# Differential attention's last units: the last head turned one step later, the output projection begun in half tiles, and the last map copies ahead of the exponentials

**Profiler page.** How to read it: one execution, slowest core, us unless ns; L and a number is a source line. 1 busy time by engine, 2 the same in 40 slices (tenths; PEclk the granted TensorE clock), 3 DMA queues, 4 the chain that set the end, 5 groups by cost and what they waited for, 6 DMA issues and landing times.

```text
span 1357.1 us, 19000 instructions
## 1 busy us (share of the span) xinstructions
PE 1338.7 (99%) x7327; PEld 1115.5 (82%) x7327; DVE 467.1 (34%) x937; ACT 493.9 (36%) x823; POOL 530.2 (39%) x421
## 2 busy tenths in 40 slices
PE   9999999999999999999999999999999999999997
PEld 7888877788888888888888888777898888888886
DVE  4364447771111111011645465554631111110105
ACT  3413266533222223211466565654333322222110
POOL 4422333234444444543343223223244444445440
PEclk9999999999999999999999999999999999999999
DMA  6301221314333332322233221212134333333321
GB/s 210 124 32 63 70 88 63 93 33 123 94 93 93 95 106 92 127 93 80 74 90 90 63 63 50 76 50 88 50 94 123 95 93 93 93 99 108 109 88 63
DMA packets 141417, 119.62 MB, mean 88 GB/s; under 512 B 5680, under 2 KB 120592, under 8 KB 141328
## 3 DMA queue, kind: packets, MB, share of 16 engines
q1 hardware_dynamic: 141088, 118.10, 27.9%
q10 hardware_dynamic: 240, 0.31, 0.1%
HBM read 116.20 MB, written 2.10 MB: 87 GB/s over the span
## 4 chain that ended last, share of the span: by engine, by line
PE 93%; DVE 3%; ACT 3%; issue 1%; DMA 0%; POOL 0%; SPq 0%; ACTq 0%; DVEq 0%
PE banks L535 28%; PE banks L537 27%; PE banks L536 27%; PE banks L930 2%; PE banks L1089 1%; PE banks L1054 1%; PE banks L615 1%; PE banks L1070 1%; PE banks L1004 1%; ACT w_hi L1247 1%; PE banks L948 1%; PE banks L991 0%; PE banks L1062 0%; DMA x_res<-in_x_dram 0%; DVE p_fox L1967 0%
## 5 line engine op out<-in xcount | busy, mean ns | idle before, releaser
L1200 POOL TENSOR_TENSOR w_lo<-w_raw,w_hi 128x512 fp32r<-128x512 f32 x417 | 530.0, 1299 | 795.5 <-ACT w_hi L1247 591.5
L535 PE MATMUL banks<-xT_lo,w_hi 128*128 128x512 f32 (+2 forms) x1024 | 383.7, 375 | 0.9 <-DVEq L1599 0.7
L537 PE MATMUL banks<-xT_hi,w_hi 128*128 128x512 f32 (+2 forms) x1024 | 380.0, 371 | 0.0
L536 PE MATMUL banks<-xT_hi,w_lo 128*128 128x512 f32 (+2 forms) x1024 | 379.8, 371 | 0.0
L1247 ACT ACTIVATE w_hi<-w_raw 128x2048 fp32r<-128x2048 f32 (+2 forms) x106 | 198.1, 1869 | 175.4 <-PE banks L537 145.4
L535 PEld LDWEIGHTS banks<-xT_lo,w_hi 128*128 128x128 f32 (+1 forms) x1024 | 191.5, 187 | 35.5 <-issue 3.3
L537 PEld LDWEIGHTS banks<-xT_hi,w_hi 128*128 128x128 f32 (+1 forms) x1024 | 191.4, 187 | 33.9
L536 PEld LDWEIGHTS banks<-xT_hi,w_lo 128*128 128x128 f32 (+1 forms) x1024 | 191.5, 187 | 32.5
L1869 DVE TENSOR_TENSOR banks<-silu_g,banks 128x512 f32<-128x512 f32 x44 | 30.6, 696 | 401.8 <-PE banks L537 401.8
L535 PE MATMUL banks<-w_lo,xT_hi 128*128 128x256 f32 (+1 forms) x480 | 157.9, 329 | 0.1
L537 PE MATMUL banks<-w_hi,xT_hi 128*128 128x256 f32 (+1 forms) x480 | 153.0, 319 | 0.0
(11 more groups left out here) (196 smaller groups left out, 1242.9 us busy)
## 6 DMA issues: line engine op xcount, KB each, us to landing
w_raw<-in_ffn_w_dram SPq DMA_DIRECT2D x92, 512.0 KB, 4.5
w_raw<-in_ffn_w_dram SPq DMA_DIRECT2D x20, 1024.0 KB, 4.9
w_raw<-in_fox_w_in_dram SPq DMA_DIRECT2D x16, 1024.0 KB, 5.8
w_raw<-in_even_w_in_dram SPq DMA_DIRECT2D x13, 1024.0 KB, 4.8
w_raw<-in_even_w_out_dram SPq DMA_DIRECT2D x4, 1024.0 KB, 5.0
w_raw<-in_fox_w_out_dram SPq DMA_DIRECT2D x4, 1024.0 KB, 4.9
x_res<-in_x_dram SPq DMA_DIRECT2D x4, 512.0 KB, 7.2
out_dram<-x_res SPq DMA_DIRECT2D x3, 512.0 KB, 2.6
```

The costliest lines, as they stand in the source:

```text
L535: mm(acc, l_hi, r_lo, start=first, stop=False)
L536: mm(acc, l_lo, r_hi, start=False, stop=False)
L537: return mm(acc, l_hi, r_hi, start=False, stop=final)
L1200: ins = nc.gpsimd.tensor_tensor(w_lo[c % RING][:, a:a + n], w_raw[c % RAW][:, a:a + n], w_hi[c % RING][:, a:a + n].bitcast(F32), ALU.subtract)
```

**Timings so far.**

- time, median of 3: 1358.43 us (1358.18 to 1358.62)
- time of the profiled execution: 1358.87 us
- its span: 1357.1 us
- TensorE (PE) busy: 1338.7 us, 99%
- VectorE (DVE) busy: 467.1 us, 34%
- ScalarE (ACT) busy: 493.9 us, 36%
- GpSimd (POOL) busy: 530.2 us, 39%
- granted TensorE clock: 0.999
- stage of the change: about 225 to 285 us
- advance of the chain of waits per 128x512 product there: 0.23 us

**Task.**

```python
o_a = _rms_norm(o_a, hgrn_g) * jax.nn.silu(heads_a(a_g).astype(F32))
...
def block(bi):
    ...
    s = jnp.einsum('bhcqd,bhckd->bhcqk', qb, k) * scale
    ...
    p = jax.nn.softmax(jnp.where(mask, s, MASK_VALUE), axis=-1)
    attn = p[:, :, 0] - lam * p[:, :, 1]
    return jnp.einsum('bhqk,bhkv->bhqv', attn, v)
...
o_b = _rms_norm(o_b, diff_g) * (1.0 - lam_init)
o = jnp.concatenate([o_a.reshape(Bsz, S, A_WIDTH), o_b.reshape(Bsz, S, B_WIDTH)], axis=-1)
return o.astype(x.dtype) @ w_out
```

**Change tried.** The turn of the last recurrent head moves from the end of step 12 to step 13, behind that step's scores. The recurrent part of the first output half is cut into eight half tiles of six products: one in step 13, two each in 14, 15 and 16, one in 17; a half tile waits only for the two heads that it reads, where before all four were waited for. On ScalarE the copies of the turned maps 10 to 13 (steps 12 to 15) go ahead of the exponentials of their step.

```diff
@@ TensorE
-            first_out = {0: token_chunk(chunk_at("out0"), "dve", o_hi_e, o_lo_e, 0, True, False,
-                                        places=(0, 1, 4, 5))}
+            def recurrent_out():
+
+                c, places = chunk_at("out0"), (0, 1, 4, 5)
+                weights_in(c)
+                for t in range(NT):
+                    key, tok = ("out0", "acc", t, c), slice(t * P, (t + 1) * P)
+                    open_bank(key, places[t], "dve")
+                    acc_bank[t] = uses[key]
+                    for k0 in (0, 2):
+                        pe.wait_ge(S["oe_hi"], k0 + 2)
+                        pe.wait_ge(S["oe_lo"], k0 + 2)
+                        for k in (k0, k0 + 1):
+                            ins = products(psum[places[t]][:, :], o_hi_e[:, k, tok], o_lo_e[:, k, tok],
+                                           hi(c, k * 512, 512), lo(c, k * 512, 512), k == 0, False)
+                        if t == NT - 1 and k0 == 2:
+                            used_alone(c, ins)
+                        yield
+
+            first_out = {0: recurrent_out()}
...
+                if s == N - 3:
+                    turn_gated(AH - 1)
+                    next(first_out[0])
                 if 2 <= s < N + 2:
                     u = s - 2
...
                 if s >= N - 2:
-                    if s == N - 2:
-                        pe.wait_ge(S["oe_hi"], AH)
-                        pe.wait_ge(S["oe_lo"], AH)
                     next(first_out[0])
+                    next(first_out[0], None)
                 if s >= 3:
                     diff_values(s - 3)
-                if gate_of(s, 1) is not None:
+                if gate_of(s, 1) is not None and gate_of(s, 1) < AH - 1:
                     turn_gated(gate_of(s, 1))
@@ ScalarE
+            def map_copy(u):
+
+                n = (u % NT + 1) * P
+                acc = full(("pT", u))
+                if u >= 2:
+                    bank, cnt, _ = uses[("diff", u - 2)]
+                    act.wait_ge(bank_full[bank], cnt)
+                release(fn(pT_diff[:, u % 2, 0:n], acc[:, 0:n], ACT.Copy), ("pT", u))
+                act.sem_inc(S["pT_done"], 1)
...
+                if N - 4 <= s < N:
+                    map_copy(s - 2)
                 if s < N:
                     i = s % NT
                     n = (i + 1) * P
...
-                if 2 <= s < N + 2:
-                    u = s - 2
-                    n = (u % NT + 1) * P
-                    acc = full(("pT", u))
-                    if u >= 2:
-                        bank, cnt, _ = uses[("diff", u - 2)]
-                        act.wait_ge(bank_full[bank], cnt)
-                    release(fn(pT_diff[:, u % 2, 0:n], acc[:, 0:n], ACT.Copy), ("pT", u))
-                    act.sem_inc(S["pT_done"], 1)
+                if 2 <= s < N - 4 or N <= s < N + 2:
+                    map_copy(s - 2)
```

**Effect.** The edit hardly moved the run time (+0.18%).

| | before | after |
|---|---|---|
| median time | 1358.67 us (17 runs, 1358.09 to 1360.71) | 1361.48 us (17 runs, 1359.82 to 1362.94) |
| ratio, 95% interval | | 1.0018 (1.0011 to 1.0024) |
| profiled execution, its span | 1358.87 us, 1357.1 us | 1359.97 us, 1358.2 us |
| PE busy | 1338.7 us | 1339.2 us |

The kernel became slower by 2.8 us, 0.18% by the ratio (0.21% by the two medians), so it stands at the 0.2% from which the change would be called slower; that it is slower at all is clear of the noise. It is outside the range of 1356.0 to 1358.7 us, and on the other side of the forecast. The profiled execution after is one of the three shortest of its 17, so its trace shows 1.1 us of the loss; where the rest is had to be found in other executions.

The account below looks back on a forecast made before the run. TensorE, busy 99% of the span, was taken to bound the kernel, with the stage's end set by the chain from last mixing to low weight parts. 1358.4 - 1.1 for the earlier table load gave 1357.3 us, range 1356.0 to 1358.7.

Parts of the forecast that it names:

- fills the place in which TensorE waited for the copy of map 11: Step 13: the half tile of six products, 1.4 us, takes up TensorE's wait behind ScalarE's copy of map 11.
- The prediction's strongest way to the slower side: Half tile before map 11's transposes delays copy, unit 14 scores, exponentials up to 1.4 us: about 1359.5 us; slower, chance 0.03.
- The expected gain of the early copies: Map 13's copy ahead of unit 15's exponentials: table load, then the chain ending the stage, about 1.1 us sooner.
- TensorE waits for the weights' low part: Before the second output half's first product, the rest of TensorE's lead becomes a wait of some 1.5 to 2 us.
- the ceiling of 3.1 us: From 225 to 262 us, TensorE's waits of 2.2, 0.5 and 0.4 us are all that can be won, 0.23%.

**Why the prediction was wrong.**

**The main cause.** The first early half tile, six products put ahead of everything else in step 13, accumulates in PSUM bank 0, and that bank still held the attention values of unit 9, which VectorE reads only at 236.64 to 236.99 us. TensorE runs in order, so it stood still for 3.04 us, until 237.20, with the transposes of map 11, the values of unit 10 and the scores of unit 14 behind it. Without that half tile, and with all else of the change, the kernel took 1357.12 us, 1.6 us less than before; with it 1361.48 us, 2.8 us more. Of the 4.4 us between the two, 2.75 us stand in the traces at full clock, from the values of unit 9 to the first product of the second output half, and the rest is a fall of TensorE's clock behind the wait. With only the PSUM banks of two token tiles exchanged, the wait fell from 3.04 to 1.72 us and the time to 1359.11 us.

**The step that failed.** The prediction said that the half tile "fills the place in which TensorE waited for the copy of map 11", 1.55 us in the kernel before. It counted the half tile's operands (weights and gated heads, both early enough) and not the place of its result. The place that it filled was not free: the gap stood after the scores of unit 14, at 237.48 to 239.02, and the half tile was put before the transposes of map 11, some 3 us earlier. TensorE's rows of the kernel before, the scores of unit 14 among them:

```profile
235.08 0.66 PE L1014 MATMUL banks<-ident,p_map 128*128 128x128 f32 x4
...
237.19 0.29 PE L1006 MATMUL banks<-diff_mask,ident_bf 128*128 128x128 bf16 x2
...
239.02 0.30 PE L1014 MATMUL banks<-ident,p_map 128*128 128x128 f32 x1 [1.55 <-ACT pT_diff L1382]
```

and the transposes of map 11 in the kernel after:

```profile
238.67 0.60 PE L1034 MATMUL banks<-ident,p_map 128*128 128x128 f32 x4
```

The half tile did not fill a gap there but opened one twice as long as the gap that it was to fill.

**The rival that was named.** The prediction's strongest way to the slower side was that the half tile delays map 11, the scores of unit 14 and the exponentials behind them by its own 1.4 us, ending at about 1359.5 us. The path was the right one: the transposes of map 11 began 3.6 us later (238.67 instead of 235.08), and the chain carried part of it to the end, table load, head roots and the weights on GpSimd each 1.0 us late. The delay of map 11 was sized too small, at the half tile's work without its wait, and there was no term for the clock. That executions at full clock came to 1359.8 to 1360.0 us, near 1359.5, is luck: 1359.5 was given without a sum, and what was reached is a delay of 3.6 us less the waits behind it that it took up.

**The second missing term, the clock.** At full clock the stretch of the change grew by 1.16 us, and the executions in which the mean granted clock stayed at 0.999 took 1359.82 to 1359.97 us. They are 3 of 17. In the two further executions profiled, at 1361.74 and 1360.92 us, the granted clock fell from 1.00 to about 0.50 (2.4 to 1.2 GHz) behind the long wait, for a part of the time from 236 to 242 us, and cost 1.7 us of full-rate work each; the same stretch was 1.65 and 1.53 us longer than at full clock. That is the rest of the median's 2.8 us. The added wait alone, in the kernel before and with no product moved, was followed by the same: 1360.35 us, and in its trace a clock of 0.82, 0.50 and 0.83 in the three windows of 2 us from 236 us on. The Trainium skill, "TensorE: Matmul & The Clock Gate", Part 1, says that the gate sets the clock by how busy TensorE has been recently and looks in a free-running window, and that the warm-up at the start of one and the same kernel differs from run to run for that reason. The traces of this kernel are in line with it: the wait is 3.04 us in all three executions of the kernel after, and the clock fell in two of them and stayed in one.

**What held.** The expected gain of the early copies, 1.1 us through an earlier table load, was there: with ScalarE's part of the change alone the kernel took 1357.51 us against 1358.88, 1.4 us less, and the load began 1.38 us sooner, or 1.01 us if counted from the values of unit 9, which leaves out what differed ahead of the change. The Trainium skill, "ScalarE: Activation LUTs", What ACT_TABLE_LOAD costs, gives about 1283 ns for a load and about 1380 ns more for a drain. The trace agrees on the load, 1.28 us, but the load begins 0.10 us after the instruction ahead of it ended (249.16), and the next activation 0.02 us after the load (249.26 + 1.28, then 250.56), so next to nothing is added here for a drain, and the measurement decides. It also held that ahead of the first product of the second output half TensorE waits for the weights' low part, but not for how long: 1.5 to 2 us were forecast, and it was 0.85 us in the kernel after, 0.51 us with the half tile left out. The gain without the half tile, 1.6 us, stayed below the ceiling of 3.1 us. What made the result was not the gain's side of the sum: there was no bound on how much waiting the new order could add.

**What to carry to other kernels.**

Before work is moved forward on an engine that runs in order, look up for each instruction not only when its operands are there but when the buffer that it writes comes free, by the last reader's row in the trace; a bank that an exception elsewhere reuses (here one unit out of sixteen) is where this goes wrong. Put filler work behind the instruction that feeds other engines, not ahead of it; this is argued from the 3.6 us by which map 11 was late, and no run tried the half tile there. On a kernel that keeps TensorE busy 99% of the time, add to the price of a new wait of 2 to 3 us that of a fall of the clock behind it, 1.5 to 1.7 us here, and take several executions: one trace can be the one in which the clock stayed up.

**What the runs showed of the hardware that was not expected.**

- An idle stretch of TensorE, 2.17 us with the added wait and 3.04 us in the kernel after, in the middle of more than 200 us of nearly full work, was followed by a granted clock of about 0.50 in three of the four executions of these two kernels that were profiled. It costs about 1.7 us of full-rate work each time. A wait of 1.72 us, in the kernel with the banks exchanged, was followed by a clock of 1.00 in the one execution profiled.
- In the kernel before, with waits of 0.54 and 1.55 us a few microseconds apart, 5 of 27 executions that ran beside the experiments took 1359.5 us or more at mean clocks of 0.997 to 0.999, the other 22 took 1358.29 to 1359.23 us. That the same fall of the clock is behind them was not seen in a trace. With the half tile left out and the copies early, the longest wait is 0.78 us, and the 11 runs lie within 0.6 us of each other.
- A wait put down in the profile to one engine can be another's: the row of 3.04 us names GpSimd, which had ended 0.96 us before, and with the banks exchanged the same wait is put down to nothing ("issue"). An unexplained distance between the named releaser's end and the start is the sign; 0.05 to 0.21 us is what those have that are borne out here.
